# Expert rounds of a two-layer decoder step: a second one-tile round, another order of weight loads, and a last round that loads and spreads by column halves

## The diff under test

Three things. In normal rounds the loads and products of a pair go gates first, then ups. The heavy round loads in the light order, does the gates of all its tiles and then the ups, and its third tile has PSUM bank 7 for itself. Round 14 is a one-tile round as round 15 is, so the eight lightest experts have 32 rows each. In the last round the four downs are loaded as eight column halves, the first four ahead of the others; the rows stay f32, each half's rows are copied once by ACT, and a spread chunk is one f32 product. The first half's four chunks stand ahead of the second half's down products.

```diff
-ROUND = [(n, e) for e in range(EPI) for n in ("moe_w_gate", "moe_w_up")] + [("moe_w_down", e) for e in range(EPI)]
+ROUND = [(n, 2 * p + e) for p in range(EPI // 2) for n in ("moe_w_gate", "moe_w_up") for e in range(2)]\
+    + [("moe_w_down", e) for e in range(EPI)]
...
-        return {HEAVY: PAIRS + 1, LAST: 1}.get(r, PAIRS) if isinstance(r, int) else PAIRS
+        return {HEAVY: PAIRS + 1, LAST - 1: 1, LAST: 1}.get(r, PAIRS) if isinstance(r, int) else PAIRS
...
-            with sp.Fori(1, LAST) as r:
+            with sp.Fori(1, HEAVY) as r:
                 load_round(r, ROUND, PLACE)
-            load_round(LAST, LIGHT_ROUND, LIGHT_PLACE)
+            load_round(HEAVY, LIGHT_ROUND, LIGHT_PLACE)
+            with sp.Fori(HEAVY + 1, LAST - 1) as r:
+                load_round(r, ROUND, PLACE)
+            load_round(LAST - 1, LIGHT_ROUND, LIGHT_PLACE)
+            load_round(LAST, LIGHT_ROUND[:2 * EPI], LIGHT_PLACE)
+            expert_of = [expert_at(sp, LAST * EPI + e) for e in range(EPI)]
+            for half in range(2):
+                cols = slice(half * 512, (half + 1) * 512)
+                for e in range(EPI):
+                    n = place("moe_w_down", e, LIGHT_PLACE)
+                    if half == 0:
+                        sp.wait_ge(k.ring_free[n % RING], LAST + n // RING)
+                    sp.dma_start(slot(k, n, D)[:, :, cols], expert_weight("moe_w_down", expert_of[e])[:, :, cols])\
+                        .then_inc(s_first_half if half == 0 else k.ring_full[n % RING], 16)
...
+        def last_spread(pe, behind):
+
+            d = done_tiles(LAST, 0)
+            pe.wait_ge(s_htc, LAST + 1)
+            for half in range(2):
+                if half:
+                    wait_light(pe, LAST, "moe_w_down")
+                    four_down(0, LIGHT_BLOCKS, 1, LIGHT_PLACE)
+                    behind(pe, 0)
+                    behind(pe, 1)
+                pe.wait_ge(s_part, 2 * d + 1 + half)
+                for c in range(4 * half, 4 * half + 4):
+                    pe.wait_ge(s_add, DC * (LAST + 1) + c - 1)
+                    nc.tensor.matmul(k.ps[:, c % 2, 0:T], last_rows[:, c * P:(c + 1) * P], last_token,
+                                     start=True, stop=True).then_inc(s_scat, 1)
+                    if half:
+                        behind(pe, c - 2)
...
-            for p in range(0 if light(r) else PAIRS):
-                for e in (2 * p, 2 * p + 1):
-                    for name in ("moe_w_gate", "moe_w_up"):
+            for p in range(0 if light(r) or heavy else PAIRS):
+                for j, name in enumerate(("moe_w_gate", "moe_w_up")):
+                    for e in (2 * p, 2 * p + 1):
                         n = place(name, e)
                         pe.wait_ge(k.ring_full[n % RING], 16 * (r + n // RING + 1))
-                for j, name in enumerate(("moe_w_gate", "moe_w_up")):
                     for c in range(DC):
...
+            for j, name in enumerate(("moe_w_gate", "moe_w_up") if heavy else ()):
+                for p in range(PAIRS):
...
+                            if c == DC - 1 and e >= len(HEAVY_TILE):
                                 mm.then_inc(k.ring_free[n % RING], 1)
...
-            if heavy:
-                pe.wait_ge(s_hid, d + 1)
-                four_up(PAIRS, "moe_w_gate", 2, HEAVY_BLOCKS)
-                four_up(PAIRS, "moe_w_up", 2, HEAVY_BLOCKS)
+                pe.wait_ge(s_rest, 2 * d)
+                four_up(PAIRS, name, THIRD_BANK, HEAVY_BLOCKS, LIGHT_PLACE)
...
-                wait_light(pe, r, "moe_w_down")
-                for half in range(2):
+                if last:
+                    pe.wait_ge(s_first_half, 16 * EPI)
+                else:
+                    wait_light(pe, r, "moe_w_down")
+                for half in range(1 if last else 2):
                     four_down(0, LIGHT_BLOCKS, half, LIGHT_PLACE)
...
+                    elif heavy and half:
+                        pe.wait_ge(s_hid, d + PAIRS + 1)
...
-            spread(pe, LAST, n=tiles(LAST), behind=x_rows if layer else nxt.sum)
+            last_spread(pe, x_rows if layer else nxt.sum)
...
-            link(nc.vector.scalar_tensor_tensor(load_bonus, light_key, lightest[:, EPI - 1:EPI], load_bonus,
+            link(nc.vector.scalar_tensor_tensor(load_bonus, light_key, lightest[:, 2 * EPI - 1:2 * EPI], load_bonus,
...
-                for q in range(2 * tiles(r)):
+                for q in range(0 if last else 2 * tiles(r)):
...
+                    if last:
+                        nc.scalar.copy(last_rows[:, cols], k.ps[:, 6 + half, :]).then_inc(s_part, 1)
+                        continue
```

More of the change, by code:

```diff
@@ L2008, in done_tiles, with own_done @@
     def done_tiles(r, late):
-        return PAIRS * r + ((r > HEAVY) - (r > LAST) if isinstance(r, int) else late)
+        return sum(tiles(q) for q in range(r)) if isinstance(r, int) else PAIRS * r + late
+    def own_done(r):
+        return sum(min(tiles(q), PAIRS) for q in range(r + 1)) if isinstance(r, int) else PAIRS * r + PAIRS
     spare = k.h.rearrange("p c t -> p (c t)")
@@ L2343, in slots_first, with spread @@
             mm.then_inc(s_ht, 1)
-        def spread(pe, r, late=0, n=PAIRS, behind=None):
+        def last_spread(pe, behind):
[14 more added lines that the diff above has]
+                        behind(pe, c - 2)
+        def spread(pe, r, late=0, n=PAIRS):
             d = done_tiles(r, late)
@@ L2396, in pe_round @@
                                                   start=(c == 0), stop=(c == DC - 1))
-                            if c == DC - 1 and not (heavy and e < len(HEAVY_TILE)):
+                            if c == DC - 1:
+                                mm.then_inc(k.ring_free[n % RING], 1)
+            for j, name in enumerate(("moe_w_gate", "moe_w_up") if heavy else ()):
+                for p in range(PAIRS):
+                    for e in (2 * p, 2 * p + 1):
+                        n = place(name, e, LIGHT_PLACE)
+                        pe.wait_ge(k.ring_full[n % RING], 16 * (r + n // RING + 1))
+                    for c in range(DC):
+                        for e in (2 * p, 2 * p + 1):
+                            n, lo = place(name, e, LIGHT_PLACE), CAP * (e % 2)
+                            mm = nc.tensor.matmul(k.ps[lo:lo + CAP, 2 + p, j * DE:(j + 1) * DE],
+                                                  xg[:, p, c, lo:lo + CAP], slot(k, n, DE)[:, c, :],
+                                                  start=(c == 0), stop=(c == DC - 1))
+                            if c == DC - 1 and e >= len(HEAVY_TILE):
                                 mm.then_inc(k.ring_free[n % RING], 1)
@@ L2580, in last_of @@
                 return place(kind, EPI - 1, LIGHT_PLACE)
-            return place(kind, 2 * p + 1 if p < PAIRS else HEAVY_BLOCKS[-1][0])
+            return place(kind, 2 * p + 1 if p < PAIRS else HEAVY_BLOCKS[-1][0],
+                         LIGHT_PLACE if tiles(r) > PAIRS else PLACE)
         def rows_done(eng, r, p, half, d):
@@ L2817, in round_ @@
                     link(own_four(PAIRS))
-                    hidden(PAIRS, d)
+                    hidden(PAIRS, d, bank=THIRD_BANK)
                 elif more:
@@ L2933, in round_ @@
                         act.wait_ge(k.ring_free[n % RING], r + n // RING + 1)
-                    nc.scalar.activation(silu[:, p, :], k.ps[:, 2 + p % 2, 0:DE], ACT.Silu).then_inc(s_sil, 1)
+                    bank = 2 + p if p < PAIRS else THIRD_BANK
+                    nc.scalar.activation(silu[:, p, :], k.ps[:, bank, 0:DE], ACT.Silu).then_inc(s_sil, 1)
                 if first:
@@ L2939, in round_, with hidden_out @@
                 slots_out(r)
-                def hidden_out(p, bank):
-                    act.wait_ge(s_hidt, d + p + 1)
-                    nc.scalar.copy(hid_t[:, p].rearrange("p m s -> p (m s)"), k.ps[:, bank, 0:DE])\
+                def hidden_out(p, bank, at=0):
+                    act.wait_ge(s_hidt, d + (max(p + 1, PAIRS) if heavy else p + 1))
+                    nc.scalar.copy(hid_t[:, p].rearrange("p m s -> p (m s)"), k.ps[:, bank, at:at + DE])\
                         .then_inc(s_hidtc, 1)
                 for p in range(min(tiles(r), PAIRS)):
-                    hidden_out(p, 6 + p)
+                    if heavy:
+                        hidden_out(p, 6, at=p * DE)
+                    else:
+                        hidden_out(p, 6 + p)
                 if not last:
@@ L2951, in round_ @@
                     act.wait_ge(s_hid, d + 3)
[L2952 to L2957 removed]
+                    four_slots_out(slot_token[:, PAIRS])
                 for q in range(2 * tiles(r)):
                     p, half = divmod(q, 2)
+                    cols = slice(half * 512, (half + 1) * 512)
                     rows_done(act, r, p, half, d)
[L2962 to L2963 removed]
+                    if last:
+                        nc.scalar.copy(last_rows[:, cols], k.ps[:, 6 + half, :]).then_inc(s_part, 1)
+                        continue
```

(1 more changed line is left out.)

58 lines of the change are left out of this document (23 added, 35 removed).

## What the kernel has to compute

```python
def swiglu(x, wg, wu, wd):
    return (jax.nn.silu(x @ wg) * (x @ wu)) @ wd
...
    scores = jax.nn.sigmoid((x @ w_router).astype(jnp.float32))
    ...
    _, idx = lax.top_k(jnp.where(emask, biased, -jnp.inf), TOP_K)
    wsel = jnp.take_along_axis(scores, idx, axis=1)
    wsel = wsel / jnp.sum(wsel, axis=-1, keepdims=True) * ROUTED_SCALE
    ...
    ybuf = lax.map(expert_block, (xbuf.reshape(nb, MOE_BLOCK, D), block_expert)).reshape(cap, D)
    routed = jnp.zeros_like(x).at[tok_s].add(ybuf[dest] * w_s[:, None].astype(x.dtype))
    shared = swiglu(x, ws_gate, ws_up, ws_down)
    return (routed + shared).reshape(Bsz, T, D)
```

## Where the time went without the edit

| | us |
|---|---|
| median of 3 runs | 1633.17 (1629.35 to 1635.56) |
| profiled execution | 1640.44 |
| its span | 1638.6 |
| PE busy in the span | 1546.1 (94%) |
| DVE, ACT, GpSimd busy | 725.4, 372.2, 96.0 |
| mean load rate | 363 GB/s over the span |

### Its profile

One profiled execution on the slowest core, in us unless ns is written; L12 is line 12 of the kernel. 1 busy time (PEld: TensorE's weight loads), 2 busy tenths in 40 slices (PEclk: granted clock), 3 DMA queues, 4 the chain that ended last, 5 costly groups with the idle time before them and its releaser, 6 DMA issues. The chain is left out here.

```text
span 1638.6 us, 29863 instructions
## 1 busy us (share of the span) xinstructions
PE 1546.1 (94%) x11302; PEld 1041.6 (64%) x11302; DVE 725.4 (44%) x2008; ACT 372.2 (23%) x784; POOL 96.0 (6%) x121
## 2 busy tenths in 40 slices
PE   6999998998999999999999799999999999999996
PEld 4778665786665665665555487766565566566563
DVE  3205434215465345345354435443744534543446
ACT  2002443203121111112111245432112111211112
POOL 0000110001000000000000000000000000010000
PEclk9999998999999999999999899999999999999999
DMA  9996799229999999999799793988999999998995
GB/s 365 387 371 244 280 392 391 99 92 368 390 420 420 420 420 421 419 419 417 323 384 418 235 292 115 347 310 318 419 420 420 420 420 421 418 417 340 367 420 201
DMA packets 150665, 580.21 MB, mean 354 GB/s; under 512 B 17341, under 2 KB 62561, under 8 KB 101290
## 3 DMA queue, kind: packets, MB, share of 16 engines
q1 hardware_dynamic: 134442, 535.74, 82.4%
q0 software_dynamic: 15488, 40.92, 6.5%
q10 hardware_dynamic: 640, 2.26, 0.3%
HBM read 568.22 MB, written 26.90 MB: 363 GB/s over the span
## 5 line engine op out<-in xcount | busy, mean ns | idle before, releaser
L2394 PE MATMUL ps<-ring,scratch 128*64 128x256 f32 x3840 | 427.1, 381 | 18.9 <-DMA ring<-in_moe_w_up 17.7
L2394 PEld LDWEIGHTS ps<-ring,scratch 128*64 128x64 f32 x3840 | 294.0, 137 | 139.2 <-issue 26.2
L2442 PE MATMUL ps<-ring,scratch 128*64 128x512 f32 x960 | 214.6, 597 | 0.0
L2355 PE MATMUL ps<-scratch 128*128 128x264 bf16 x1488 | 183.0, 276 | 5.3 <-issue 4.3
L697 PE MATMUL ps<-hT,ring 128*128 128x264 f32 x768 | 185.5, 397 | 1.3 <-ACT hT L379 1.3
L2780 DVE SCALAR_TENSOR_TENSOR scratch<-scratch,ps 128x256 f32<-128x256 f32 x64 | 30.8, 481 | 347.1 <-ACT scratch L2934 340.3
L697 PEld LDWEIGHTS ps<-hT,ring 128*128 128x128 f32 x768 | 149.6, 196 | 32.6 <-issue 2.8
L2355 PEld LDWEIGHTS ps<-scratch 128*128 128x128 bf16 x1488 | 131.2, 97 | 58.2 <-issue 20.2
L2442 PEld LDWEIGHTS ps<-ring,scratch 128*64 128x64 f32 x960 | 62.4, 136 | 126.0 <-issue 93.1
L2747 DVE TENSOR_TENSOR scratch<-scratch,ps 128x264 f32<-128x264 f32 x240 | 103.3, 430 | 77.0 <-PE ps L2355 76.6
L2934 ACT ACTIVATE scratch<-ps 128x256 f32<-128x256 f32 x64 | 24.6, 384 | 440.9 <-PE ps L2394 421.2
(11 more groups left out here) (396 smaller groups left out, 1367.3 us busy)
## 6 DMA issues: line engine op xcount, KB each, us to landing
ring<-in_moe_w_gate SPq DMA_DIRECT2D x128, 1024.0 KB, 18.6
ring<-in_moe_w_up SPq DMA_DIRECT2D x128, 1024.0 KB, 18.9
ring<-in_moe_w_down SPq DMA_DIRECT2D x128, 1024.0 KB, 16.2
ring<-in_ada_w SPq DMA_DIRECT2D x48, 1024.0 KB, 12.4
ring<-in_ret_w_in SPq DMA_DIRECT2D x24, 1024.0 KB, 16.4
ring<-in_state_ret SPq DMA_DIRECT2D x16, 1024.0 KB, 14.7
out_ret_sample<-ring POOLq DMA_DIRECT2D x16, 1024.0 KB, 8.9
ring<-in_gla_w_in SPq DMA_DIRECT2D x12, 1024.0 KB, 12.0
```

The lines of the kernel that those rows point to most:

```text
L2355: mm = nc.tensor.matmul(k.ps[:, c % 2, 0:T], parts_of(p)[:, s, c * P:(c + 1) * P], slot_token[:, p, :], start=(p == 0 and s == 0), stop=(p ...
L2394: mm = nc.tensor.matmul(k.ps[lo:lo + CAP, 2 + p, j * DE:(j + 1) * DE], xg[:, p, c, lo:lo + CAP], slot(k, n, DE)[:, c, :], start=(c == 0), ...
L2442: mm = nc.tensor.matmul(k.ps[lo:lo + CAP, 6 + half, :], hid_t[:, p, m, lo:lo + CAP], slot(k, n, D)[:, m, half * 512:(half + 1) * 512], sta ...
```

## Measured

New time over old: 0.9883, so faster.

The changed kernel takes 1614.94 us (median of 4 runs, 1611.35 to 1615.37) where the kernel before took 1634.02 on the same chip: a ratio of 0.9883, with a 95% interval of 0.9863 to 0.9903. Run again later beside other kernels it gave 0.9891 [0.9871, 0.9910]. The prediction was 1609.8 in a range of 1602 to 1624.

The account below looks back on a forecast made before the run. Loads at 420 GB/s and PE were taken to run near their limit together, the balance breaking in round 12. Gains of 14.1 us (layer 0) and 9.3 (layer 1), together 23.4, from 1633.2 give 1609.8; range 1602 to 1624.

Parts of the forecast that it names:

- Order of loads and products in normal rounds: Gates first lets PE enter round 12 3.56 us earlier; worth nothing until round 12, except at the stage's start.
- start gain: At the expert stage's start the second load can be issued 3.5 us earlier; taken as 1 us per layer, bounds 0 to 2.2.
- Heavy round: Round 12: gate slots free earlier, PE 7.2 us earlier; 7.3 us of load time returns in layer 0, 4.6 in layer 1.
- the first stop: Round 12: round 13's first gate load was held until 799.92; said to be gone, with three gate slots free at 785.3.
- Round 14 as one tile: Round 14 takes 18.3 us and about 1.5 for the next gather, in place of 28.5; buys only that PE does not bind.
- Down halves: Last round's downs: twice the transfers, in 2 KB runs, at 405 GB/s against 420; cost 0.4 us, bounds 0 and 1.
- The second rival: Last round: down halves pay their fixed part each, 2.2 us apiece, 35 us in all, so 1645; chance 0.05.
- Work behind the last load: Last landing to last sum: products save 2.6 and 2.1 us, copy and four chunks save 5.3 and 3.0, layers 0 and 1.
- The charge for the clock: PE waits more in rounds 14 and 15, so its products slow; charged 1.7 us in layer 0 and 1 in layer 1.
- The next stage "a fixed distance later": End of layer 0: the next stage starts after a norm, a fixed distance behind the last sum, so layer 0's gain carries on.
- The first: Rival: load stops move into light rounds 14 and 15, four of about 1.5 us, 6 per layer; 1622 us; chance 0.18.
- the third rival: Loads gain nothing, as PE's new heavy-round order meets a wait; only the tails gain; 1627 us; chance 0.08.

Follow-up runs that it names:

- The tail alone: Kernel before with only the last round's down halves, f32 rows and one f32 product per spread chunk; round 14 kept two tiles: 1633.88 us, 1.0003.
- a pad four times as long: Changed kernel with 96 one-column products, in place of 24, added to the row lists at the start of layer 0's expert stage: 1620.03 us.

## Looking back

### Why the prediction came out as it did

**Order of loads and products in normal rounds.** PE 3.56 us earlier into round 12: measured 3.45, and undoing it cost 3.2 and 3.4 per layer. The start gain of 1 us per layer was mis-sized: from the first gate product to the mark layer 0 went from 343.5 to 344.3 us and layer 1 from 347.0 to 346.1, in sum nothing. It was bounded by 0 and 2.2, and 0 was right.

**Heavy round.** Round 13 starts 7.6 us earlier from the mark (predicted 7.2), the wait on bank 7 and the wait for the third hidden tile show no idle time, and the last landing comes 6.8 and 4.2 us earlier from the mark (predicted 6.9 and 4.2 without the start gain). From round 12's last down to round 13's, 33.5 us pass, 2.6 more than at full pace, where I took 1.5. The step that failed is the one that called the first stop the larger one and its cause removed: the expected rate over 784 to 816 did not come, 238, 86 and 332 stand in its last three rows. The stop moved to the downs, a new stop in round 13, which I had named as a sign against the prediction; I had the downs join 1.6 us before the queue is empty, and they joined as it emptied. Against the mark, their issue comes 0, 1.4, 3.4 and 7.5 us later than in the changed kernel with, in turn, the change, the old heavy order, the old normal order and both (the kernel before, which has the old round 14 and the old tail too); the last landing or the second halves come 0, 1.45, 3.2 and 6.8 later in layer 0. So the issue of round 13's downs sets what the loads lose, and the order of the gates ahead of them sets almost nothing. Most of the 7.2 also belongs to another edit than I booked it under: 3.5 is the normal order's, and the rest is PE's wait of 2.05 us in round 12 and the 1.7 that its products then took longer, which the new normal order alone cuts to a wait of 1.47 at full speed. Beside it the heavy order is worth 1.4 and 0.6 us, which the median does not show.

**Round 14 as one tile.** "The 9 us saved here buy only that PE does not bind" is right in direction: PE now waits 5 to 6 us for round 15's gates. The chain that I gave for the end of the layer, from the last down's landing on, was wrong for the kernel before. Its PE reached the downs 0.8 us behind that landing, after a wait of 0.46 for ACT and none for a load. PE's own chain was the bound, with the loads just below it. The tail alone is worth nothing (1.0003), the one-tile round costs 9 us to undo, the tail 10.5: the terms of tail and landings in my sum exist only together with that round. The sum came near because the change shortens both chains, and because the two ended 0.8 us apart in layer 0 and 0.25 in layer 1 before, so that counting from the landing started at the right time for the wrong reason; that part was luck.

**Down halves.** 0.4 us taken, 0.7 by the rates, inside 0 to 1. The second rival, a fixed part for each transfer, falls: even 16 quarters cost no more than 2.4 us a layer.

**Work behind the last load.** From the last landing to the last sum 9.3 us in place of 15.9 in layer 0, and 7.2 in place of 12.4 in layer 1: 6.6 and 5.2 saved (the forecast of about 7 in place of 14 counts to the start of the last sums: 7.3 and 13.9 in layer 0), where 2.6 + 5.3 - 1.7 = 6.2 and 2.1 + 3.0 - 1 = 4.1 were predicted. The charge for the clock did not fall due on the path: the gate products of round 15 do take 5.89 us (granted clock 0.61), but loads are awaited behind them anyway, and the halves run at full speed. The new wait of the sums for ACT's squares, 1.08 us, cost about 0.3.

**The next stage "a fixed distance later".** This step failed: 13.05 us for 9.8, 3.3 of layer 0's gain lost, by where PE's program is cut.

**The sum.** Mark to last sum 13.4 + 9.4, less 3.3, is 19.5; the medians say 19.1. Against the predicted 23.4 the start gain lacks 2.0 and the switch 3.3, and the tails give 1.5 back. The forecast's mechanism stood but for the stop in round 13, the chain at the layer's end and the next stage. The first and the third rival fell: over 816 to 872, the light rounds' loads in layer 0, the rate stays at 416 to 423 GB/s in every stretch of 8 us, and the loads did gain.

### What to carry to other kernels

When two chains end within a microsecond of each other, here loads and TensorE, an edit to one is worth nothing until the other is shortened too; ask of each edit what it gives alone, and test it both alone and undone. When a queue in order stands dry, look for the slot that is freed last and not for the first one that is awaited, as filling the queue earlier moves the stop and doesn't remove it. Before crediting an edit with a few microseconds, compare the distances between stages that it didn't touch.

### What was not expected of the hardware

The length of the program alone moved the switch between two stages by 3.3 us (13.05 and 9.79); with a pad four times as long the stage behind it took 4 us more, in one run. The DMA rate fell with the run length while the engines stayed busy: 418, 392 and 352 GB/s at 8, 2 and 1 KB, and 348 with transfers of 1 MiB in packets of about 1 KB. And a wait of 5.1 us cost the 32 products behind it 2.0 us, as they ran at the lower clock.
